# One program block in place of two in a hybrid encoder step on eight cores

## The chip, the cores and the metric

One Trainium2 chip, all eight cores, each with its own copy of one program. Core c computes 128 prompt positions and one decode request of 16 positions, so it owns 144 positions. The cores exchange nothing. The metric is the device time in microseconds of the slowest core.

## The reference, cut to what matters

One transformer layer (model width 1024, feed-forward width 4096) runs over 1024 prompt positions and over eight requests of 16 new positions with 256 cached ones. Four groups of four attention heads read one RMS-normed input, and their outputs are concatenated:

```python
xn = _rmsnorm(h, g_attn)
aq, ak, av, bq, bk, bv, cq, ck, cv, dq, dk, dv, dlogf = _project(xn, w_in, b_f)
# a: stick-breaking, b: sliding window with sinks, c: differential, d: forgetting attention
o = jnp.concatenate([a_out, b_out, c_out, d_out], axis=-1)
h = h + o @ w_out
hn = _rmsnorm(h, g_mlp)
h = h + jnp.square(jax.nn.relu(hn @ w_up)) @ w_down
h = h + jax.nn.sigmoid(h @ w_ple_gate) * (p_l @ w_ple_proj)
# y = _rmsnorm(h, g_final); the new keys, values and log gates are returned too
```

## The kernel before

Everything is laid out with features on the partitions. A list of steps, SCHED, is made once; each engine walks the same list and emits its own part of every step, so the list sets the order on each engine. The steps are: V, K, Q (value, key and query projections of a group), S, X, X2, X3 (scores and softmax of a head), T (turning the weights), O (weights times values), CN and HN (norm of the differential heads), PLE n (block n of p @ w_ple_proj, n from 0 to 7) and HALF n (block n of the output projection over the heads of groups A and C). The groups come in the order A, C, D, B. The attention steps of a group are merged into the projections of the next one; those of D and B run beside the projections of B and the PLE and HALF steps.

Order around the change, on TensorE: Q B 0, the last scores of D, Q B 1 (the last user of the normed input x; 16 rows of L1100), then O of D's heads 2 and 3 (L1243), PLE 0 (L1267), T of D (L1225), O of D's sample queries (L1254), HALF 0 (L1279), scores of B's heads 0 and 1 (L1185, L1187), PLE 1, scores of B's heads 2 and 3, HALF 1, and so on. Then come the last half of the output projection (L1601), up, down and gate (L1575, 64 weight tiles up to w_down) and the sums of squares (L1583).

On VectorE: the reading of Q B 1 out of PSUM (queries_out, L868), the weights of D's sample queries (L949, L951), two copies of O results (L969, L971), and for HALF 0 `h = projected + x_own` (L1015). The row maxima of B's scores (L912, L916) stand behind it. ScalarE follows with the exponentials (L745, L746) from which the score banks come free again. x_own (called xres in the code) is the residual input: 576 KB, loaded by one transfer (L1463), 144 fp32 a partition and feature block.

SyncE's queue carries the weights. The first 4-deep ring holds the tiles of the projections, and its last four loads (L1341) are two tiles of w_ple_proj and two of w_out, which wait for the splitting or the use of the tile that they replace; the last one waits for TensorE's Q B 1. A second ring of 12 tiles, x_own, h, the ple result and all the buffers of the MLP lie in the memory that x_hi, x_lo, x_own_normed, x_rstd and the split value weights used until then (it is freed by `early.close()`), so they may be written only after VectorE has read Q B 1.

The program makes sure of this with two blocks. CUT (L239) is the place in the list after Q B 1. The first block emits SCHED[:CUT], the second SCHED[CUT:] and all that follows. At the end of the first block (L1320) every engine waits until all five have come there, and jumps to its part of the second (L1460 and below). Helper names: `projected(eng, step)` waits until TensorE has finished a projection, `evacuated(eng, step)` until its result has been read out of PSUM.

Of the kernel before, what the change touches and what calls it, by code (L numbers as in the profile page):

```python
# [39 lines left out]
P = 128  # L40
D = 1024
KD = D // P
SEQ, DEC_S, PAST = 1024, 16, 256
SLOTS = SEQ // P
# [4 lines left out]
HD = 64  # L49
# [181 lines left out]
def encoder(nc, i, o):  # L231
    with ExitStack() as ctx:
# [3 lines left out]

        SCHED = schedule()
        PROJ = numbered(s for s in SCHED if s[0] in ("V", "K", "Q", "TAB", "F", "FT", "O", "PLE", "HALF", "HN"))
        CUT = 1 + SCHED.index(("Q", "B", 1))  # L239
        SPLITS = numbered(s for s in SCHED if s[0] == "W")  # L240
        SCORES = numbered(lane for s in SCHED if s[0] == "S" for lane in lanes_of(*s[1:]))
        TURNS = numbered(s for s in SCHED if s[0] == "T")
# [47 lines left out]
        with ExitStack() as mem, ExitStack() as early:  # L290
# [359 lines left out]
            def act_steps(act, steps):  # L650
# [108 lines left out]
                for step in steps:  # L759
# [7 lines left out]
                    elif kind == "W":  # L767
                        split(*step[1:])
                    elif kind == "V":
                        if step[1] != "A":  # L770
                            values_out(step)
                    elif kind == "E":
                        values_out(("V", "A", step[1]))
                    elif kind == "G":
                        gates()
                    elif kind == "FT":

                        projected(act, step)
                        nc.scalar.copy(fcum[0][64:65, :], slots[64:65, :]).then_inc(f_hi, 1)
                        for n in (1, 2):  # L780
                            nc.scalar.mul(fcum[n][64:65, :], slots[64:65, 0:fcum[n].shape[-1]], 0.0).then_inc(f_hi, 1)
                        for n, part in enumerate(fcum_banks(step)):
                            nc.scalar.mul(fcum[n][0:4, :], part, -1.0).then_inc(f_hi, 1)
                    elif kind == "PLE":
                        projected(act, step)
                        nc.scalar.copy(ple[:, step[1], :], bank(step)[:, 0:OWN]).then_inc(read_sem(step), 1)
                    elif kind == "X":
                        attend(step[1], step[2])
                    elif kind == "X3" and step[1] == "A":
                        u = step[2]  # L790
                        scores_read(act, "A", u)
                        nc.scalar.activation(probs("A", u), second("A", u), ACT.Exp).then_inc(weights["A"], 1)
                    elif kind == "T" and evacuator(step) == "scalar":
                        turned_out(step)
                    elif kind == "HN":
                        evacuated(act, step)
                        nc.scalar.activation(hn, hn, ACT.Ln).then_inc(h_ln, 1)
                        act.wait_ge(h_ln, 1)
                        nc.scalar.activation(hn, hn, ACT.Exp, scale=-0.5).then_inc(h_rstd, 1)
# [517 lines left out]
                    elif kind == "HN":  # L1317
                        sum_head_squares(step)

            with nc.Block() as block:  # L1320
                @block.sync
                def _(sp):
                    def x_chunk(c, k):
                        cols, k = slice(c * CH, c * CH + CH), slice(*k)
                        if c == 3:

                            sp.wait_ge(x_lo, KD)
                        sp.dma_start(xc[c][:, k, :], i["x_turned"].rearrange("p (k n) -> p k n", k=KD)[:, k, cols]).then_inc(x_rest if k.start else x_in[c], 16)

                    def x_rows(t):  # L1330
                        rows = P if t < SLOTS else DEC_S
                        if t >= 4 and t % 2:
                            sp.wait_ge(n_odd, (t - 4) // 2 + 1)
                        elif t >= 4:
                            sp.wait_ge(n_even, (t - 4) // 2 + 1)
                        sp.dma_start(work[0:rows, t % 4, :], i["x_rows"][t * P:t * P + rows, :]).then_inc(rows_in[t % 4], 16)
                    sp.dma_start(gains[:, :], i["gains"]).then_inc(gain_in, 16)
                    for n in range(IN_RING):
                        if n >= RING:
                            tile_used(sp, n - RING)  # L1340
                        sp.dma_start(ring[:, n % RING, :], tile_source(n)).then_inc(w_in[n % RING], 16)  # L1341

                        if n == 0:
                            x_chunk(0, (0, 4))
                        elif n == 1:
                            x_chunk(0, (4, KD))
                            for c in range(1, 4):
                                x_chunk(c, (0, KD))
                            for t in range(4):
                                x_rows(t)  # L1350
                            for lo, hi in PARTS:
                                sp.dma_start(const(lo, hi - lo), i["constants"][:, lo:hi]).then_inc(const_in, 16)
                        elif n == 2:
                            for t in range(4, SLOTS + 1):
                                x_rows(t)
                        elif n == 3:
                            sp.dma_start(pT[:, :, :], i["p_turned"].rearrange("p (k n) -> p k n", k=2)).then_inc(p_in, 16)

                @block.gpsimd
                def _(pool):  # L1360
                    pool_steps(pool, SCHED[:CUT])

                @block.scalar
                def _(act):
                    act.dma_start(oneh, i["onehot"]).then_inc(tab_in, 16)
                    act.dma_start(tab[:, :], i["rel_bias"]).then_inc(tab_in, 16)
                    nc.scalar.preload_act_table_set("sqrt_and_others")
                    act.dma_start(wf[:, :, :], i["w_gates"].rearrange("p (k c) -> p k c", k=KD)).then_inc(wf_in, 16)
                    act_steps(act, SCHED[:CUT])

                @block.vector
                def _(dve):
                    nc.vector.memset(ones[:, :], 1.0).then_inc(ready, 1)
                    for x in range(2):
                        nc.vector.memset(QT[x][:, :, OWN:QW], 0.0).then_inc(ready, 1)
                    nc.vector.memset(gx[:, :, :], 0.0).then_inc(ready, 1)
                    nc.vector.memset(xsum[:, SLOTS:SLOTS + 1], 1.0).then_inc(ready, 1)
                    nc.vector.memset(added["C"][:, :], 0.0).then_inc(ready, 1)
                    nc.vector.memset(halves[:, :], 0.0).then_inc(ready, 1)
                    dve.wait_ge(ready, 7)  # L1380
                    for half in range(2):
                        at = slice(HD * half, HD * half + HD)
                        nc.vector.memset(halves[at, at], 1.0).then_inc(ready, 1)
                    nc.vector.memset(added["B"][:, :], 0.0).then_inc(zero_done, 1)
                    dve_steps(dve, SCHED[:CUT])
# [74 lines left out]
            with nc.Block() as block:  # L1460
                @block.sync
                def _(sp):
                    sp.dma_start(xres[:, :, :], i["x_turned"].rearrange("p (k n) -> p k n", k=KD)[:, :, OWN0:TOK]).then_inc(res_in, 16)  # L1463
                    for n in range(IN_RING, len(TILES)):
                        if n - RING2 >= IN_RING:
# [28 lines left out]

                @block.scalar
                def _(act):
                    def own_root(x):
# [21 lines left out]

                @block.vector  # L1520
                def _(dve):
                    def own_mean(x):
# [37 lines left out]

                @block.tensor
                def _(pe):
                    def product_free(step):
                        n = LINEAR[step] - PRODUCTS
                        if n >= 0:
# [12 lines left out]
                    def add_squares(x, d):  # L1578
# [163 lines left out]
```

## Time and profile before

| | us |
|---|---|
| runs of the kernel | 457.88, 475.08, 510.82 (median 475.08) |
| profiled execution | 458.54 |
| its slowest core, first to last instruction (span) | 456.7 |
| spans of the eight cores | 447.5 to 456.7 |
| TensorE busy in the slowest core | 431.5 (94%) |
| VectorE, ScalarE, GpSimd busy | 156.0, 127.2, 50.8 |
| DMA, bytes moved | 71.60 MB, mean 157 GB/s |

Times in the rows below are microseconds from the start of the named core's span. Mean granted TensorE clock: 1.00 is 2.4 GHz, 0.50 is 1.2 GHz. Of the 458.54 us, 1.84 lie outside the slowest core's span.

### The profile page before, as it was taken

Reading aid. Unit: us, or ns where it says so; the run is one execution under the profiler, and the core shown is the slowest. Engines: PE = TensorE matmul, PEld = TensorE weight load, DVE = VectorE, ACT = ScalarE, POOL = GpSimd, SP = SyncE. Lnnn points to the kernel's source line nnn. Section 1 sums busy time; section 2 is a strip of 40 time slices with the busy share of each in tenths; the row PEclk is TensorE's granted clock in tenths of the full one; section 3 lists DMA queues with packets and bytes.
Section 4 is the critical chain, followed back from the end, with each engine's and each line's share of the span. In section 5 each row is a group of like instructions: output and inputs, shape, how many; then the busy total and the mean of one; then the engine's idle time right before and its main releaser. Section 6 shows DMA issues by size and latency. Waiting matters only on the chain. (4 is left out here: it accounts for less than half of the span.)

```text
span 456.7 us, 8254 instructions; the slowest of 8 cores (447.5 to 456.7 us)
## 1 busy us (share of the span) xinstructions
PE 431.5 (94%) x3491; PEld 404.2 (89%) x3491; DVE 156.0 (34%) x316; ACT 127.2 (28%) x275; POOL 50.8 (11%) x67
## 2 busy tenths in 40 slices
PE   8899799999999999999989987999999999999993
PEld 7899699898999888799977876999999999999992
DVE  3675445545453543224323416322111100000124
ACT  3664411736221434122235314313111100000022
POOL 0012735200122000100242000000000000000002
PEclk9999889999999999979999999999999999999998
DMA  7985977320025010000530169778887837888501
GB/s 194 275 266 129 291 206 213 123 84 0 14 98 191 4 46 1 15 1 2 193 113 6 42 151 335 277 216 239 277 273 256 276 118 271 279 242 308 189 1 52
DMA packets 25924, 71.60 MB, mean 157 GB/s; under 512 B 3648, under 2 KB 9896, under 8 KB 25888
## 3 DMA queue, kind: packets, MB, share of 16 engines
q1 hardware_dynamic: 22672, 64.79, 44.3%
q0 software_dynamic: 2976, 6.22, 4.9%
q8 instruction: 28, 0.46, 0.4%
q10 hardware_dynamic: 240, 0.07, 0.1%
q14 instruction: 8, 0.07, 0.0%
HBM read 69.43 MB, written 3.32 MB: 159 GB/s over the span
## 5 line engine op out<-in xcount | busy, mean ns | idle before, releaser
L1045 PE MATMUL projected<-w_values_hi,x_hi 128*128 128x256 f32 (+3 forms) x240 | 69.4, 289 | 4.2 <-DVE x_lo L806 2.4
L1047 PE MATMUL projected<-w_values_hi,x_lo 128*128 128x256 f32 (+3 forms) x240 | 67.4, 281 | 0.0
L1046 PE MATMUL projected<-w_values_lo,x_hi 128*128 128x256 f32 (+3 forms) x240 | 67.3, 281 | 0.0
L1575 PE MATMUL scores<-h_times_gain,weight_ring 128*128 128x144 f32 x512 | 63.3, 286 | 0.5 <-DVE h_times_gain L1534 0.5
L1575 PE MATMUL scores<-hidden,weight_ring 128*128 128x144 f32 x512 | 63.0, 286 | 0.8 <-ACT hidden L1509 0.8
L1575 PEld LDWEIGHTS scores<-hidden,weight_ring 128*128 128x128 f32 x512 | 62.8, 190 | 1.0 <-ACT hidden L1509 1.0
L1575 PEld LDWEIGHTS scores<-h_times_gain,weight_ring 128*128 128x128 f32 x512 | 62.9, 190 | 0.7 <-DVE h_times_gain L1534 0.7
L1045 PE MATMUL projected<-x_hi,w_keys_hi 128*128 128x260 f32 x192 | 56.6, 295 | 0.1
L1047 PE MATMUL projected<-x_hi,w_keys_lo 128*128 128x260 f32 x192 | 55.4, 288 | 0.0
L1046 PE MATMUL projected<-x_lo,w_keys_hi 128*128 128x260 f32 x192 | 55.3, 288 | 0.0
L1045 PEld LDWEIGHTS projected<-w_values_hi,x_hi 128*128 128x128 f32 (+1 forms) x240 | 42.1, 176 | 6.7 <-issue 2.9
L1046 PEld LDWEIGHTS projected<-w_values_lo,x_hi 128*128 128x128 f32 (+1 forms) x240 | 42.2, 176 | 0.8
L1047 PEld LDWEIGHTS projected<-w_values_hi,x_lo 128*128 128x128 f32 (+1 forms) x240 | 42.2, 176 | 0.7
L1045 PEld LDWEIGHTS projected<-x_hi,w_keys_hi 128*128 128x128 f32 x192 | 37.4, 195 | 0.4 <-DVE keys_turned L863 0.3
L1046 PEld LDWEIGHTS projected<-x_lo,w_keys_hi 128*128 128x128 f32 x192 | 37.5, 195 | 0.0
L1047 PEld LDWEIGHTS projected<-x_hi,w_keys_lo 128*128 128x128 f32 x192 | 37.4, 195 | 0.0
L1541 DVE SCALAR_TENSOR_TENSOR hidden_relu<-scores,rms 128x144 f32<-128x144 f32 x32 | 9.7, 307 | 47.7 <-PE scores L1575 47.7
L1512 ACT ACTIVATE x_own<-scores 128x144 f32<-128x144 f32 x8 | 2.3, 292 | 77.3 <-PE scores L1575 77.3
L1545 DVE TENSOR_TENSOR h_turned<-scores,h_turned 128x144 f32<-128x144 f32 x8 | 2.5, 308 | 61.3 <-PE scores L1575 61.3
L1509 ACT ACTIVATE hidden<-hidden_relu 128x144 f32<-128x144 f32 x32 | 10.2, 323 | 47.3 <-DVE hidden_relu L1541 47.3
L1489 POOL TENSOR_SCALAR x_own<-h_times_gain,gain_columns 128x144 f32<-128x144 f32 x2 | 1.5, 752 | 190.8 <-DVE h_times_gain L1552 190.8
L863 DVE TENSOR_TENSOR keys_turned<-projected,x_rstd 128x260 f32<-128x260 f32 (+1 forms) x21 | 9.0, 428 | 33.5 <-PE projected L1047 32.2
(241 smaller groups left out, 610.5 us busy)
## 6 DMA issues: line engine op xcount, KB each, us to landing
weight_ring<-w_up SPq DMA_DIRECT2D x32, 512.0 KB, 4.8
weight_ring<-w_down SPq DMA_DIRECT2D x32, 512.0 KB, 5.3
weight_ring<-w_v SPq DMA_DIRECT2D x8, 512.0 KB, 4.8
work<-x_rows SPq DMA_DIRECT2D x8, 512.0 KB, 11.2
weight_ring<-w_q SPq DMA_DIRECT2D x8, 512.0 KB, 8.0
weight_ring<-w_out SPq DMA_DIRECT2D x8, 512.0 KB, 10.3
weight_ring<-w_ple_gate SPq DMA_DIRECT2D x8, 512.0 KB, 6.0
weight_ring<-w_k SPq DMA_DIRECT2D x6, 512.0 KB, 8.3
```

Of the source, the lines that this page charges most:

```text
L863: nc.vector.tensor_tensor(KT[BUF[g]][:, j, lo:hi], bank(step)[:, 0:hi - lo], rstd[:, lo:hi], ALU.mult).then_inc(read_sem(step), 1)
L1045: nc.tensor.matmul(out, ah, bh, start=first, stop=False)
L1046: nc.tensor.matmul(out, ah, bl, start=False, stop=False)
L1047: return nc.tensor.matmul(out, al, bh, start=False, stop=last)
L1489: nc.gpsimd.tensor_scalar(sg[:, d, :], y[:, d, :], gains[:, G_FIN + d:G_FIN + d + 1], None, ALU.mult).then_inc(y_gain, 1)
L1509: nc.scalar.activation(hid[:, f, :], up[:, f % 4, :], ACT.Square).then_inc(hid_done, 1)
L1512: nc.scalar.activation(sg[:, d, :], product_bank(("gate", d)), ACT.Sigmoid).then_inc(product_read(("gate", d)), 1)
L1541: nc.vector.scalar_tensor_tensor(up[:, f % 4, :], product_bank(("up", f)), 0.0, r[:, 0, :], ALU.max, ALU.mult).then_inc(product_read(("up" ...
L1545: nc.vector.tensor_tensor(h[:, d, :], product_bank(step), h[:, d, :], ALU.add).then_inc(product_read(step), 1)
L1575: last = nc.tensor.matmul(product_bank(step), w[:, (k % KD) * P:(k % KD) * P + P], operand[:, k, :], start=k == 0, stop=k == blocks - 1)
```

## The change

There is one block instead of two. The meeting of the five engines after Q B 1, and each engine's jump to the second block, are gone. In their place SyncE waits for the reading of Q B 1 before it issues the x_own transfer, with the loads of the second ring behind it, and ScalarE waits for it before it writes the first ple block. VectorE needs no new wait: it reads Q B 1 itself and writes h after x_own has arrived. The step list, all shapes and all other waits stay as they were. The diff, cut:

```diff
@@ in the setup
-        CUT = 1 + SCHED.index(("Q", "B", 1))
@@ act_steps: the first ple projection of the step list
                     elif kind == "PLE":
                         projected(act, step)
+                        if step[1] == 0:
+                            evacuated(act, ("Q", "B", 1))
                         nc.scalar.copy(ple[:, step[1], :], bank(step)[:, 0:OWN]).then_inc(read_sem(step), 1)
@@ early.close() and every definition of the second block now stand ahead of the one block
+            early.close()
+            LINEAR = numbered([("out", d) for d in range(KD)] + [("up", f) for f in range(FF // P)]
...
             with nc.Block() as block:
                 @block.sync
                 def _(sp):
...
                         elif n == 3:
                             sp.dma_start(pT[:, :, :], i["p_turned"].rearrange("p (k n) -> p k n", k=2)).then_inc(p_in, 16)
 
-                @block.gpsimd
-                def _(pool):
-                    pool_steps(pool, SCHED[:CUT])
...
-                @block.tensor
-                def _(pe):
-                    pe.wait_ge(ready, 1)
-                    pe_steps(pe, SCHED[:CUT])
...
-            early.close()
...
-            with nc.Block() as block:
-                @block.sync
-                def _(sp):
+                    evacuated(sp, ("Q", "B", 1))
                     sp.dma_start(xres[:, :, :], i["x_turned"].rearrange("p (k n) -> p k n", k=KD)[:, :, OWN0:TOK]).then_inc(res_in, 16)
                     for n in range(IN_RING, len(TILES)):
...
-                    pool_steps(pool, SCHED[CUT:])
+                    pool_steps(pool, SCHED)
...
-                    act_steps(act, SCHED[CUT:])
+                    act_steps(act, SCHED)
...
-                    dve_steps(dve, SCHED[CUT:])
+                    dve_steps(dve, SCHED)
...
+                    pe.wait_ge(ready, 1)
...
-                    pe_steps(pe, SCHED[CUT:])
+                    pe_steps(pe, SCHED)
```

TensorE around the end of the first block, before (the names are those of PSUM and SBUF tensors; Q B 1 is the part that reads x_own_normed):

```order
L1100 MATMUL projected<-x_own_normed,weight_ring 128x144 [waits weights_in1,x_own_times_gain,projection_read1]
L1100 MATMUL projected<-x_own_normed,weight_ring 128x144 x7
L1320 UNCONDITIONAL_BRANCH
L1561 UNCONDITIONAL_BRANCH [waits barrier_Pool_Activation_PE_DVE_SP_release]
L1243 MATMUL projected<-weights_turned,values 64x128 [waits turn_read1,projection_read1,turn_read0,values_A_times_rstd,projection_read0]
L1243 MATMUL projected<-weights_turned,values 64x128 x15
L1267 MATMUL projected<-ple_inputs,weight_ring 128x144 [waits weights_in2,ple_inputs_in,projection_read1]
```

and of the change:

```order
L1101 MATMUL projected<-x_own_normed,weight_ring 128x144 [waits weights_in1,x_own_times_gain,projection_read1]
L1101 MATMUL projected<-x_own_normed,weight_ring 128x144 x7
L1244 MATMUL projected<-weights_turned,values 64x128 [waits turn_read1,projection_read1,turn_read0,values_A_times_rstd,projection_read0]
L1244 MATMUL projected<-weights_turned,values 64x128 x15
L1268 MATMUL projected<-ple_inputs,weight_ring 128x144 [waits weights_in2,ple_inputs_in,projection_read1]
```

The two branches and the wait for all engines are gone from TensorE; the same matmuls follow each other with the waits that they had.

SyncE at the same place, before:

```order
L1341 DMA weight_ring<-w_ple_proj 128x1024 [waits weights_split] x2
L1341 DMA weight_ring<-w_out 128x1024 [waits projection_full] x2
L1320 UNCONDITIONAL_BRANCH
L1461 UNCONDITIONAL_BRANCH [waits barrier_Pool_Activation_PE_DVE_SP_release]
L1463 DMA x_own<-x_turned 128x8x144
L1468 DMA weight_ring<-w_out 128x1024 x6
L1468 DMA weight_ring<-w_up 128x1024 x6
```

and of the change:

```order
L1407 DMA weight_ring<-w_ple_proj 128x1024 [waits weights_split] x2
L1407 DMA weight_ring<-w_out 128x1024 [waits projection_full] x2
L1426 DMA x_own<-x_turned 128x8x144 [waits projection_read1]
L1431 DMA weight_ring<-w_out 128x1024 x6
L1431 DMA weight_ring<-w_up 128x1024 x6
```

SyncE's wait for all engines has become the wait projection_read1, for VectorE's reading of Q B 1; the x_own transfer stands behind the second w_out tile as before.

## Rows read from the trace of the kernel before

**Rows 1.** Cores: span and mean granted TensorE clock of three of the eight.

```profile
core 0: 456.7 us, clock 0.982
...
core 4: 456.4 us, clock 0.981
core 5: 448.6 us, clock 0.993
```

**Rows 2.** Timeline, TensorE, core 0: start, duration, instruction, [idle before <-releaser].

```profile
263.00 2.21 PE L1100 MATMUL projected<-x_own_normed,weight_ring 128*128 128x144 f32 x16
266.41 1.97 PE L1243 MATMUL projected<-weights_turned,values 128*64 128x128 f32 x32 [1.20 <-PEq L1320]
...
270.96 1.25 PE L1279 MATMUL projected<-heads_turned,weight_ring 128*128 128x144 f32 x8
...
273.74 0.65 PE L1267 MATMUL projected<-ple_inputs,weight_ring 128*128 128x144 f32 x4
276.67 0.70 PE L1185 MATMUL scores<-keys_turned,queries_turned 64*128 64x256 f32 x4 [2.28 <-ACT work L746]
```

**Rows 3.** Timeline, VectorE, core 0.

```profile
265.24 0.31 DVE L868 SCALAR_TENSOR_TENSOR queries_turned<-projected,x_rstd 128x144 f32<-128x144 f32 x1 [1.61 <-PE projected L1100]
266.01 0.16 DVE L949 RECIPROCAL row_recip<-row_sums 128x1 f32<-128x1 f32 x1 [0.46 <-PEq L1320]
...
274.31 0.31 DVE L1015 TENSOR_TENSOR h_turned<-projected,x_own 128x144 f32<-128x144 f32 x1 [3.04 <-DMA x_own<-x_turned]
```

**Rows 4.** Timeline, SyncE's queue, core 0: merged issues, waits between them included.

```profile
259.88 5.69 SPq L1341 DMA_DIRECT2D weight_ring<-w_out  x2
265.98 0.55 SPq L1463 DMA_DIRECT2D x_own<-x_turned  x1
```

**Rows 5.** Chain that ended last, core 0, in order: start, duration, what.

```profile
265.98 8.24 DMA x_own<-x_turned
...
277.37 1.06 PE scores L1187 x4
278.43 0.98 PE projected L1279 x8
...
307.73 58.81 PE scores L1575 x480
...
367.29 63.00 PE scores L1575 x512
```

**Rows 6.** Busy time by stretch, core 0; last: PEclk, DMA share, GB/s.

```profile
266.00:267.00 1.00, 0.59 (x11) 0.62 (x13) 0.53 (x2) 0.00 (x0) 0.00 (x0) 1.00 1.32 66
267.00:268.00 1.00, 1.00 (x24) 1.00 (x22) 0.00 (x0) 0.00 (x0) 0.00 (x0) 1.00 0.39 127
268.00:269.00 1.00, 1.00 (x13) 0.83 (x9) 0.29 (x1) 0.00 (x0) 0.00 (x0) 1.00 0.93 327
269.00:270.00 1.00, 0.39 (x4) 0.10 (x2) 0.00 (x0) 0.80 (x3) 0.00 (x0) 1.00 0.77 126
```

**Rows 7.** The x_own line, core 5: issue time, and time to landing.

```profile
L1463 SPq DMA_DIRECT2D x_own<-x_turned x1: 550/550/550, 258.8 to 258.8; - x1
...
DMA to landing us min/median/max: 6.2/6.2/6.2
```

**Rows 8.** Chain that ended last, core 5.

```profile
266.35 0.44 DVE row_max_no_sink L912
```

**Rows 9.** Busy time by stretch, core 4, as in rows 6.

```profile
272.00:275.00 3.00, 0.32 (x3) 0.33 (x4) 2.20 (x10) 1.55 (x7) 0.00 (x0) 1.00 1.00 314
...
276.00:279.00 3.00, 3.00 (x12) 2.79 (x11) 1.17 (x4) 1.49 (x6) 0.00 (x0) 0.50 0.97 299
```

**Rows 10.** Chain that ended last, core 4.

```profile
275.38 1.71 PE scores L1187 x4
277.09 1.92 PE projected L1279 x8
```

**Rows 11.** Waits of TensorE, core 4, 255 to 310: total, times, longest.

```profile
PE scores L1185 <- ACT work L746: 3.2, 1, 3.2
```

More of the change, by code:

```diff
@@ L1318, in pe_steps @@
                         sum_head_squares(step)
-            with nc.Block() as block:
-                @block.sync
-                def _(sp):
[L1323 to L1357, printed above, removed]
-                @block.gpsimd
-                def _(pool):
-                    pool_steps(pool, SCHED[:CUT])
[L1363 to L1385, printed above, removed]
-                @block.tensor
-                def _(pe):
-                    pe.wait_ge(ready, 1)
-                    pe_steps(pe, SCHED[:CUT])
@@ L1462, in _, with x_chunk, x_rows @@
                 def _(sp):
+                    def x_chunk(c, k):
+                        cols, k = slice(c * CH, c * CH + CH), slice(*k)
+                        if c == 3:
+                            sp.wait_ge(x_lo, KD)
+                        sp.dma_start(xc[c][:, k, :], i["x_turned"].rearrange("p (k n) -> p k n", k=KD)[:, k, cols]).then_inc(x_rest if k.start else x_in[c], 16)
+                    def x_rows(t):
+                        rows = P if t < SLOTS else DEC_S
+                        if t >= 4 and t % 2:
+                            sp.wait_ge(n_odd, (t - 4) // 2 + 1)
+                        elif t >= 4:
+                            sp.wait_ge(n_even, (t - 4) // 2 + 1)
+                        sp.dma_start(work[0:rows, t % 4, :], i["x_rows"][t * P:t * P + rows, :]).then_inc(rows_in[t % 4], 16)
+                    sp.dma_start(gains[:, :], i["gains"]).then_inc(gain_in, 16)
+                    for n in range(IN_RING):
+                        if n >= RING:
+                            tile_used(sp, n - RING)
+                        sp.dma_start(ring[:, n % RING, :], tile_source(n)).then_inc(w_in[n % RING], 16)
+                        if n == 0:
+                            x_chunk(0, (0, 4))
+                        elif n == 1:
+                            x_chunk(0, (4, KD))
+                            for c in range(1, 4):
+                                x_chunk(c, (0, KD))
+                            for t in range(4):
+                                x_rows(t)
+                            for lo, hi in PARTS:
+                                sp.dma_start(const(lo, hi - lo), i["constants"][:, lo:hi]).then_inc(const_in, 16)
+                        elif n == 2:
+                            for t in range(4, SLOTS + 1):
+                                x_rows(t)
+                        elif n == 3:
+                            sp.dma_start(pT[:, :, :], i["p_turned"].rearrange("p (k n) -> p k n", k=2)).then_inc(p_in, 16)
+                    evacuated(sp, ("Q", "B", 1))
                     sp.dma_start(xres[:, :, :], i["x_turned"].rearrange("p (k n) -> p k n", k=KD)[:, :, OWN0:TOK]).then_inc(res_in, 16)
@@ L1496, in _ @@
                 def _(act):
+                    act.dma_start(oneh, i["onehot"]).then_inc(tab_in, 16)
+                    act.dma_start(tab[:, :], i["rel_bias"]).then_inc(tab_in, 16)
+                    nc.scalar.preload_act_table_set("sqrt_and_others")
+                    act.dma_start(wf[:, :, :], i["w_gates"].rearrange("p (k c) -> p k c", k=KD)).then_inc(wf_in, 16)
                     def own_root(x):
@@ L1521, in _ @@
                 def _(dve):
+                    nc.vector.memset(ones[:, :], 1.0).then_inc(ready, 1)
+                    for x in range(2):
+                        nc.vector.memset(QT[x][:, :, OWN:QW], 0.0).then_inc(ready, 1)
+                    nc.vector.memset(gx[:, :, :], 0.0).then_inc(ready, 1)
+                    nc.vector.memset(xsum[:, SLOTS:SLOTS + 1], 1.0).then_inc(ready, 1)
+                    nc.vector.memset(added["C"][:, :], 0.0).then_inc(ready, 1)
+                    nc.vector.memset(halves[:, :], 0.0).then_inc(ready, 1)
+                    dve.wait_ge(ready, 7)
+                    for half in range(2):
+                        at = slice(HD * half, HD * half + HD)
+                        nc.vector.memset(halves[at, at], 1.0).then_inc(ready, 1)
+                    nc.vector.memset(added["B"][:, :], 0.0).then_inc(zero_done, 1)
                     def own_mean(x):
```

## The prediction, made before the changed kernel ran

> **What bounds the kernel now.** I read four views: the cores, the timelines of the engines around the meeting at L1320, the chain that ended last, and the busy time by stretch with its DMA columns. The cores come first, because the time is that of the slowest. Cores 0 and 4 take 456.7 and 456.4 us, core 5 only 448.6 [rows 1]. A gain counts only if cores 0 and 4 have it too, so the sum is made on core 0 and the others serve as bounds. TensorE is busy for 94% of core 0's span. The late part is one stretch of matmuls after the other: 58.81 us from 307.73 and 63.00 from 367.29 stand whole in the chain that ended last, with 0.75 us between them [rows 5]. Whatever is won or lost before 300 us thus reaches the end at full size.
>
> Around the meeting the timeline of TensorE has two gaps [rows 2]. Q B 1 ends at 263.00 + 2.21 = 265.21, and the next matmul starts at 266.41 with 1.20 us of idle time before it, released at L1320: this is the meeting. The second gap comes 7 us later: PLE 1 ends at 273.74 + 0.65 = 274.39, and the scores of B's heads 2 and 3 start at 276.67, after 2.28 us. They wait for ScalarE (L746), ScalarE for the row maxima of VectorE, and VectorE stood still for 3.04 us until x_own had landed [rows 3]. HALF 0, the other input of that addition, had long been there: 270.96 + 1.25 = 272.21 [rows 2]. The chain that ended last says the same: on core 0 it begins with the 8.24 us of the x_own transfer, issued at 265.98 and landed at 274.22 [rows 5], and does not pass through TensorE's first gap at all. Two waits thus stand in a row, and the later one is set by a transfer. The question of this change is how much earlier x_own lands.
>
> **What the change removes.** *TensorE.* Its 1.20 us [rows 2] go whole. What O of D's heads 2 and 3 needs is there: its bank was free and its weights turned before Q B 1 ended, or the gap would have another releaser. All up to PLE 1 moves 1.20 us ahead. Nothing in between is late for it: the last weights of D are made by VectorE, which itself starts up to 0.46 us earlier [rows 3], and have 2 us until TensorE turns them. Then TensorE stands before the same scores at 273.19 in place of 274.39. Unless x_own lands earlier, the second gap grows from 2.28 to 3.48 us and the gain on the path is zero.
>
> *VectorE.* It reads Q B 1 from 265.24 to 265.55 and goes on at 266.01 [rows 3]. Its 0.46 us vanish into the 3.04 us for which it waits later. ScalarE and GpSimd have nothing ready at the meeting, so they win nothing. ScalarE's added wait is for 265.55; its first ple block needs PLE 0, which ends about 2 us after that. It costs nothing, and behind it on ScalarE stand only turns of D that come still later.
>
> *SyncE.* The last w_out issue of the first ring ends at 259.88 + 5.69 = 265.57 [rows 4], and the reading for which the new wait stands ends at 265.55 [rows 3]. The x_own issue moves from 265.98 to some 265.6, by at most 265.98 - 265.57 = 0.41 us. Behind it on the queue are six w_out and then the w_up tiles, which move with it; TensorE needs none of them before 280 us.
>
> **How much earlier x_own lands.** This term the trace doesn't state, so I bound it. If a landing always came 8.24 us after the issue, it would move by the whole 0.41 us. The lower bound is zero: the transfer stands behind the second w_out tile, whose issue hangs on Q B 1 and doesn't move. The stretches speak for zero [rows 6]. From 266 to 269 the DMA engines moved 66 + 127 + 327 = 520 KB, which is one w_out tile (512 KiB, 524 thousand bytes). At 269 the rate falls to 126 GB/s while the engines are still 0.77 busy, which is how a transfer in pieces of 576 bytes must look beside one in pieces of 4 KB. So x_own's data began to flow 3 us after its issue, when w_out was through. An issue 0.41 us sooner would wait 0.41 us longer. I take 0.
>
> The Trainium skill (page "DMA: Bandwidth & Descriptors", section on queues, rings and completion order) says that a queue's descriptors are consumed in ring order on each DMA engine. By that rule the landing stays at 274.22; without it the sum would be 0.41 us lower. The trace agrees, by the 520 KB ahead of the fall in rate.
>
> **Sum.** -1.20 on TensorE, +1.20 in the gap behind it, 0 for x_own, 0 for the rest: 458.54 + 0 = 458.5 us, against the profiled execution (span 456.7 and 1.84 outside). Cores like core 5 do win: there x_own lands at 258.8 + 6.2 = 265.0 [rows 7], ahead of the scores that let the row maxima start at 266.35 [rows 8]. With the addition to h (0.3 us) between them, the maxima could start at 265.3, about 1.0 us earlier. But that core has 8.1 us to spare.
>
> The median of the runs shown is 475.08 us, 16.5 above the profiled execution, and runs of this one program go from 457.88 to 510.82. My sum knows nothing of that spread; it belongs to the low end.
>
> **Rivals.**
> 1. *The meeting's cost comes through on the slow cores.* The DMA engines were 1.32 busy at only 66 GB/s from 266 to 267 [rows 6], while on core 5 x_own landed 6.2 us after its issue, 2.0 sooner than on core 0. Something holds up the first pieces of w_out just as five engines jump to new code. If the jumps do it and it goes with them, x_own lands up to 2.0 us sooner, and since TensorE is 1.20 us ahead by then, the row maxima can follow it. That gives 458.54 - 2.0 = 456.5 at most; I put this case at the size of the meeting, 1.20 us, or 457.3. Against it: core 5 meets and jumps too, without the delay. The Trainium skill (page "Runtime: NRT & Kernel Launch", section "Instruction fetch mechanics") says that a taken branch outside the prefetched pages forces a fetch of instructions. By that rule this case would be the likelier one; the trace doesn't bear it out on core 5, which jumped as well and had its 6.2 us [rows 7].
> 2. *The longer gap costs TensorE's clock: slower.* Core 4 shows it. It waits 3.2 us before the same scores [rows 11], with 0.32 us busy from 272 to 275, and then runs at 0.50, which is 1.2 GHz, from 276 to 279 [rows 9]. The price stands in the chain: 1.71 for L1187 and 1.92 for L1279 [rows 10] against 1.06 and 0.98 on core 0 [rows 5], together +1.6 us. Core 0 waits 2.28 us at full clock; the change makes it 3.48, past core 4's. If its clock falls as there, the time is 458.54 + 1.6 = 460.1 us. It decides once core 0's gap is over about 3 us. Against it: the total idle time doesn't grow, it is only put together, and core 4, which has the loss already, sits 0.3 us below core 0. The Trainium skill (page "TensorE: Matmul & The Clock Gate", section on HAM oscillation) says that waits for DMA between bursts of matmuls make TensorE fall back to the lower clock. Core 4 agrees, core 0 so far doesn't.
> 3. *x_own follows its issue after all:* 458.54 - 0.41 = 458.1 us.
>
> **How the numbers follow.** Forecast (no change, or the 0.41 of rival 3): 0.62. Rival 1: 0.18. Rival 2: 0.15. The rest, 0.05, is for what I don't see. Within the forecast's own case the time is 457.5 to 460.0, since two quiet runs of one program already differ by 0.66 (457.88 and 458.54). The range begins at 456.5, the bound of rival 1. Upward, rival 2 asks for 461; it reaches to 476 because the median of a few runs of the unchanged program was 475.08, and a few runs of the next may lie the same way. About 2% (9.2 us) is what a measurement of this kernel can tell from no change. No case reaches it: faster would need eight times the meeting, and slower would need about as much loss again as core 0 has from its clock in the whole span, (1 - 0.982) x 456.7 = 8.2 us [rows 1]. Hence 0.02 faster, 0.95 within 2%, 0.03 slower.
>
> **What would show it.** In the changed profile TensorE should have no gap behind Q B 1, and the gap before the scores of B's heads 2 and 3 should be about 3.5 us on cores that waited 2.3 (4.4 where it was 3.2). The issue of x_own should come 0.3 to 0.4 us after Q B 1 ends where it was 0.77, and its time to landing should be 0.4 us longer, so that the landing stays 9.0 us behind the end of Q B 1 (274.22 - 265.21). If that distance falls to 8.6, rival 3 holds, if to 7 or so, rival 1. A clock of 0.50 behind the gap on core 0 means rival 2. The forecast is wrong if the slowest core's stretch from the end of Q B 1 to the end changes by more than half a microsecond at equal clock.

## The result, and the profile after

| | before | changed |
|---|---|---|
| median of 20 runs each | 457.11 us | 459.01 us |
| lowest run | 455.48 | 457.1 |
| ratio of the two, 95% interval | | 1.0035 [1.002, 1.0049] |
| profiled execution | 458.54 | 458.01 |
| span of its slowest core | 456.7 (core 0) | 456.2 (core 3) |

The ratio says 1.6 us slower (0.0035 x 457.11), far inside 2%. The forecast was no change. Ratios, mean clocks and mean spans here leave out executions, or single dies, that ran at a lower clock as a whole, whatever the kernel. Two more comparisons of the same two kernels stand among the experiments.

The cores of the changed kernel, answering to [rows 1]:

```profile
core 0: 448.0 us, clock 0.995
...
core 3: 456.2 us, clock 0.982
core 4: 446.1 us, clock 0.991
```

Timeline of TensorE on core 3, now the slowest (start, duration, instruction, idle time before it), answering to [rows 2]:

```profile
259.75 2.21 PE L1101 MATMUL projected<-x_own_normed,weight_ring 128*128 128x144 f32 x16
261.88 1.97 PE L1244 MATMUL projected<-weights_turned,values 128*64 128x128 f32 x32
...
269.21 0.65 PE L1268 MATMUL projected<-ple_inputs,weight_ring 128*128 128x144 f32 x4
273.30 1.23 PE L1186 MATMUL scores<-keys_turned,queries_turned 64*128 64x256 f32 x4 [3.44 <-ACT work L745]
```

Q B 1 ends at 261.96, and O of D's heads follows without a gap. The scores of B's heads 2 and 3 (from here on **B23**) start at 273.30, after 3.44 us of idle time, 11.34 us behind Q B 1; before it was 276.67 - 265.21 = 11.46 [rows 2]. Their four L1186 rows took 0.70 us then and take 1.23 now.

VectorE and SyncE's queue on core 3, answering to [rows 3, 4]:

```profile
262.22 0.15 DVE L950 RECIPROCAL row_recip<-row_sums 128x1 f32<-128x1 f32 x1
...
270.95 0.31 DVE L1016 TENSOR_TENSOR h_turned<-projected,x_own 128x144 f32<-128x144 f32 x1 [4.21 <-DMA x_own<-x_turned]
```

```profile
256.62 5.69 SPq L1407 DMA_DIRECT2D weight_ring<-w_out  x2
262.36 0.55 SPq L1426 DMA_DIRECT2D x_own<-x_turned  x1
```

VectorE's wait for x_own has grown from 3.04 to 4.21 us. The issue comes 0.40 us behind Q B 1 (0.77 before). The chain that ended last, answering to [rows 5]:

```profile
262.36 8.50 DMA x_own<-x_turned
...
273.30 1.23 PE scores L1186 x4
274.52 2.00 PE scores L1188 x4
276.53 1.92 PE projected L1280 x8
278.45 0.96 PE projected L1268 x4
...
307.20 58.81 PE scores L1555 x480
...
366.75 63.00 PE scores L1555 x512
```

x_own lands at 270.86, 8.90 us behind Q B 1 (9.01 before). From the start of B23 to the 480 matmuls it is now 307.20 - 273.30 = 33.90 us, where core 0 before took 307.73 - 276.67 = 31.06. That is 2.84 us more, and nothing else in the stretch from Q B 1 to the end of the span has grown: 456.2 - 261.96 = 194.24 us against 456.7 - 265.21 = 191.49, so +2.75, of which -0.12 is B23's earlier start. The reason stands in the stretches of core 3 (last columns: PEclk, DMA share, GB/s):

```profile
269.80:273.20 3.40, 0.06 (x1) 0.00 (x0) 1.83 (x8) 1.38 (x7) 0.00 (x0) 0.89 0.91 292
273.20:275.00 1.80, 1.70 (x5) 1.03 (x6) 0.73 (x4) 0.17 (x1) 0.00 (x0) 0.50 1.08 339
275.00:281.00 6.00, 6.00 (x36) 5.45 (x34) 2.77 (x12) 2.37 (x9) 0.00 (x0) 0.64 0.97 341
```

Behind the gap TensorE is granted 0.50 (1.2 GHz). A mean of 0.64 over the 6 us from 275 means 0.50 for 0.36 x 6 / 0.5 = 4.3 of them, and 0.89 over the gap that the clock had fallen 0.11 x 3.4 / 0.5 = 0.75 us before its end. In stretches of half a microsecond it stood at 0.50 for 6.8 us in all, 6.0 of them behind B23's start; half of that, 3.0 us, is about the 2.84 found in the chain. That the slowest core's span is nonetheless 0.5 us shorter than before comes from the part ahead of Q B 1, which ends 3.25 us sooner (261.96 against 265.21) on this core of this execution.

Core 4 of the same execution is the other kind, in its chain:

```profile
257.20 6.45 DMA x_own<-x_turned
...
266.10 0.70 PE scores L1186 x4
...
297.12 58.81 PE scores L1555 x480
```

x_own landed early, B23 came 9.30 us behind Q B 1 after a gap of 1.39, at full clock, and 31.02 us lie between it and the 480 matmuls. And core 0 kept the full clock behind a gap as long as core 3's: its chain has B23 at 267.94 and the 480 matmuls at 299.00, 31.06 us apart, as in the kernel before.

All eight cores, before and changed (us; the landing is good to 0.1 us; the gap is the idle time before B23; "low" is how long the clock stood at 0.50 from that gap on):

| core | 0 | 1 | 2 | 3 | 4 | 5 | 6 | 7 |
|---|---|---|---|---|---|---|---|---|
| before: x_own lands behind Q B 1 | 9.0 | 8.8 | 7.8 | 9.7 | 9.9 | 6.9 | 7.5 | 7.6 |
| gap | 2.28 | 2.14 | 1.25 | 3.02 | 3.20 | 1.26 | 1.25 | 1.26 |
| low | | 3.4 | | | 3.4 | | | |
| changed: x_own lands | 8.9 | 8.9 | 6.7 | 8.9 | 6.9 | 8.9 | 8.1 | 9.1 |
| gap | 3.40 | 3.47 | 1.25 | 3.44 | 1.39 | 3.48 | 2.62 | 3.64 |
| low | | 3.4 | | 6.8 | | | | 6.8 |

### The profile page after: what moved, and what is told of

Read it like the earlier page. It is cut to its first block, busy times and chain, and to the rows that moved or that the text cites. A ratio compares the mean times of both kernels' runs of the same rounds, so it can differ in the third digit from the quotient of the medians.

```text
span 456.2 us, 8244 instructions; the slowest of 8 cores (446.1 to 456.2 us)
## 1 busy us (share of the span) xinstructions
PE 431.7 (95%) x3491; PEld 403.7 (88%) x3491; DVE 156.4 (34%) x316; ACT 127.3 (28%) x275; POOL 50.7 (11%) x67
## 4 chain that ended last, share of the span: by engine, by line
PE 77%; DMA 8%; DVE 5%; ACT 4%; issue 3%; SPq 2%; POOL 1%; DVEq 0%; ACTq 0%; POOLq 0%
PE scores L1555 31%; PE projected L1046 8%; PE projected L1048 8%; PE projected L1047 8%; PE scores L1199 3%; PE projected L1101 3%; DMA weight_ring<-w_k 3%; PE turned L1226 2%; PE projected L1244 2%; DMA x_own<-x_turned 2%; DMA keys_turned<-x_turned 2%; PE scores L1581 2%; PE projected L1280 2%; DVE w_values_lo L851 1%; DMA work<-x_rows 1%
## 6 DMA issues: line engine op xcount, KB each, us to landing
work<-x_rows SPq DMA_DIRECT2D x8, 512.0 KB, 10.3
```

## The experiments

All kernels compute the reference in full. Where one says so, it adds work whose result nobody reads. "Theory 1" in the texts below is rival 2 of the prediction: the joined gap makes TensorE's clock fall more often and for longer.

**The idle time split again.** One block, but TensorE waits behind Q B 1 for a reciprocal of 104 columns on VectorE (unused work), about as long as it used to wait in the meeting:

```diff
                         queries_out(step)
+                        if step == ("Q", "B", 1):
+                            evacuated(dve, step)
+                            nc.vector.reciprocal(hg[:, 0, 0:104], ones[:, 0:104]).then_inc(padded, 1)
...
                         queries(step)
+                        if step == ("Q", "B", 1):
+                            pe.wait_ge(padded, 1)
```

> One block, but TensorE alone is held about 1.2 us behind Q B 1 (it waits for a reciprocal of 104 columns that VectorE adds behind its reading of Q B 1; the result is not used). The idle time is split again as before, 1.2 and 2.3 us, while SyncE, ScalarE and GpSimd stay free of the meeting. Theory 1, the clock: the joined gap of 3.4 to 3.6 us makes TensorE's clock fall more often and for longer; then the time goes back to that of the kernel before, ratio 0.998 to 1.001. Rival, the new order of the queues: the x_own issue and the loads behind it 0.4 us sooner, or the code without a jump, cost the 1.6 us; then the ratio stays 1.0035.

No ratio came of it. TensorE on core 0:

```profile
263.40 1.97 PE L1247 MATMUL projected<-weights_turned,values 128*64 128x128 f32 x32 [1.24 <-DVE h_times_gain L999]
...
274.58 0.88 PE L1189 MATMUL scores<-keys_turned,queries_turned 64*128 64x256 f32 x4 [3.20 <-ACT work L745]
```

The first gap is back (1.24 us), but x_own came late on this core and the second gap is 3.20 long all the same. On cores 0 to 5 the second gaps were 3.20, 1.26, 1.78, 1.71, 1.25 and 2.89; the clock fell behind the two long ones, for 3.4 us each. This fits theory 1 but doesn't test it, since x_own's landing set the gap and not my edit.

**The gap filled.** One block; ahead of B23 TensorE does 10 or 24 matmuls of ones into a free bank (unused work):

```diff
                     elif kind == "S":
+                        if step == ("S", "B", 2):
+                            m = 1 + TURNS["T", "D", SAMPLE, 0]
+                            turn_read(pe, m - 2)
+                            for _ in range(10):
+                                nc.tensor.matmul(TB[m % 2][:, 0:P], ones[:, :], ones[:, :], start=True, stop=True)
                         scores(step)
```

> One block, with 10 matmuls of 128x128 on constants into a free PSUM bank ahead of the scores of B's heads 2 and 3, about 1.25 us at full clock; their results are not used. The gap on cores with a late x_own shrinks from 3.5 to 2.2 us, and nothing waits longer, since even the cores with the shortest gap have 1.25 us. Theory 1: clock as in the kernel before, ratio 0.998 to 1.001. Rival: ratio stays 1.0035.

> As the run with 10 matmuls, but with 24, about 3.0 us: the gap on late cores shrinks to 0.5 us; cores with a gap of 1.3 us are held up by 1.7 us, which brings them to the pace of the late ones. Theory 1: still less clock lost than in the kernel before, ratio 0.995 to 1.000 by the slowest core. Rival: 1.0035 or more, because added work can only delay.

TensorE on core 0, with 10 (first) and with 24:

```profile
267.69 2.39 PE L1313 MATMUL turned<-ones 128*128 128x128 f32 x20
```

```profile
269.32 5.52 PE L1313 MATMUL turned<-ones 128*128 128x128 f32 x48
274.77 0.70 PE L1186 MATMUL scores<-keys_turned,queries_turned 64*128 64x256 f32 x4
```

Each matmul took 0.23 to 0.24 us, nearly twice what I had reckoned, so both fillers were too long. Ten left gaps of 2.1 to 2.3 us on three late cores, and behind two of these (2.31 us each) the clock fell, behind 2.13 it didn't. The ratio is 0.999 [0.993, 1.0049]. Twenty-four covered every gap; the clock fell on none of the eight cores, but B23 came 13.19 us behind Q B 1 on all, and the ratio is 1.0023 [0.9969, 1.0077]. Neither ratio decides between theory 1 and its rival (1.0035), since both intervals hold it. The mean clock of all cores rose to 0.990 and 0.990, from 0.9867 of the changed kernel. With TensorE busy through the gap the clock stayed up on all eight cores; the time this gave back was spent on the filler.

**x_own ahead of the w_out tile.** One block; on SyncE's queue x_own is issued before the last tile of the first ring:

```diff
                     for n in range(IN_RING):
+                        if n == IN_RING - 1:
+                            evacuated(sp, ("Q", "B", 1))
+                            sp.dma_start(xres[:, :, :], ...).then_inc(res_in, 16)
...
-                    evacuated(sp, ("Q", "B", 1))
-                    sp.dma_start(xres[:, :, :], ...).then_inc(res_in, 16)
```

> One block, with the x_own transfer issued ahead of the second w_out tile instead of behind it. If the landing is set by the tile ahead of it in the queue, it comes 2 us sooner: 6.3 to 7.0 us behind the end of Q B 1 in place of 8.9, the scores of B's heads 2 and 3 start at 9.2 to 9.4 us in place of 11.4, and the gap falls to 1.3 us. Theory 1: 2.1 us of path and the clock loss are both saved, ratio 0.991 to 0.996. Rival (the cost lies elsewhere): 2.1 us of path saved from the slower kernel, ratio 0.998 to 1.000. If x_own is slow by itself and not by the tile ahead, it lands at 8.4 or later and little changes.

x_own landed 4.8 to 5.6 us behind Q B 1 on five cores, but 8.3, 7.5 and 8.4 on cores 0, 4 and 6, with nothing ahead of it on its queue. The x_own line on core 0 (issue time, then time to landing), and the stretch behind its gap of 2.87 us:

```profile
L1407 SPq DMA_DIRECT2D x_own<-x_turned x1: 551/551/551, 261.7 to 261.7; - x1
...
DMA to landing us min/median/max: 8.0/8.0/8.0
```

```profile
271.00:277.50 6.50, 5.39 (x18) 4.42 (x19) 2.75 (x12) 2.67 (x12) 0.00 (x0) 0.53 0.99 318
```

The tile ahead thus accounts for part of the landing: five cores came at 5.6 or sooner, and none of 24 of the changed kernel before 6.2. On three cores something else holds the transfer (core 0's DMA engines had stood still until its issue, and moved only 48 to 110 GB/s in each microsecond from 264 to 267). Their gaps are 2.87, 2.07 and 2.91 us, and the clock fell behind the first and the last. The slowest core is one of these: 0.9994 [0.9908, 1.0079].

**The changed kernel twice more.** To see how steady its ratio and its gaps are, without an edit:

> The changed kernel once more, beside the others of this call. Ratio 1.002 to 1.005 as measured; the mean granted clock of its undisturbed cores 0.986 to 0.987, against 0.989 to 0.990 in the kernel before. If the first measurement was chance, both are the same.

> The changed kernel for the third time, for the size of the effect: 1.0035 and 0.9991 so far. Theory 1: between 1.000 and 1.004, with a mean clock of 0.986 to 0.988.

0.9991 [0.996, 1.0023] and 1.0019 [0.9987, 1.005]. The loss of the first comparison, 1.0035, is thus the largest of three: they go from a gain of 0.1% to a loss of a third of a per cent, and two of the intervals hold 1. The gaps before B23 were 4.24, 1.26, 3.65, 3.43, 4.89, 1.26, 3.43, 1.26 in the one profile and 1.25, 3.47, 3.28, 1.29, 1.25, 4.31, 2.89, 3.70 in the other. Over the three profiles of the changed kernel, 24 cores: behind 15 gaps of 2.89 us or more the clock fell 11 times, ten times for 6.8 us and once for 3.4; behind nine gaps of 2.62 or less it never fell. Before, four of eight gaps were over 2.1, and the clock fell behind two of them (2.14 and 3.20, not 2.28 and 3.02), for 3.4 us each. Of the low time of the 24 cores 59.6 us lay behind B23's start, where TensorE works and half of it is lost: 59.6 x 0.5 / 24 = 1.2 us a core, against 2 x 3.4 x 0.5 / 8 = 0.4 before. The mean clock agrees: 0.9867 +- 0.0003 over 308 cores of the changed kernel, 0.9886 +- 0.0002 over 400 of the one before (standard errors, from all comparisons together). The mean span didn't grow with it: 452.24 +- 0.20 against 452.66 +- 0.14, a difference of 0.42 +- 0.25. That the early cores' gain makes up for the falls there is argued: B23 comes 1.1 to 1.2 us sooner on them. The metric is the slowest core, and the losses lie on the late cores.

**The wait moved out of the way.** HALF 0's addition of x_own on VectorE goes behind the row maxima of B's heads 0 and 1, which need nothing of it; once in one block, once in two:

```diff
                     elif kind == "X":
                         attend(step[1], step[2])
+                        if step == ("X", "B", 1):
+                            half_out(("HALF", 0))
                     elif kind == "HALF":
-                        projected(dve, step)
-                        if step[1] == 0:
-                            dve.wait_ge(res_in, 16)
-                        nc.vector.tensor_tensor(h[:, step[1], :], bank(step)[:, 0:OWN], xres[:, step[1], :], ALU.add).then_inc(read_sem(step), 1)
+                        if step[1]:
+                            half_out(step)
```

> One block, and VectorE adds x_own to HALF 0 behind the row maxima of B's heads 0 and 1 instead of ahead of them; the bank of HALF 0 is wanted again only for HALF 1. The maxima no longer wait for x_own. Theory 1: the scores of B's heads 2 and 3 start 9.2 us behind the end of Q B 1 on every core (11.3 to 11.5 on the late ones of the changed kernel), the gap is 1.3 us on all, no core loses its clock behind it, ratio 0.990 to 0.995, mean clock 0.990 or more. Rival: the cost of the one block lies elsewhere, then this gives 2.2 us from 1.0035, that is 0.998 to 0.999.

> Two blocks, with the same later addition. The meeting is then on the path: the scores of B's heads 2 and 3 start 10.4 us behind the end of Q B 1 (9.2 with one block). Both theories: ratio 0.994 to 0.998. Between this and the same with one block lies what the meeting is worth where nothing covers it, 1.1 to 1.2 us by theory 1; if one block costs something of its own elsewhere, the two are equal or the one block is slower.

TensorE, then VectorE, on core 0 of the one-block kernel:

```profile
271.05 0.70 PE L1192 MATMUL scores<-keys_turned,queries_turned 64*128 64x256 f32 x4 [1.25 <-ACT work L745]
```

```profile
268.91 0.42 DVE L913 TENSOR_REDUCE row_max_no_sink<-scores 128x1 f32<-128x256 f32 x1 [2.24 <-PE scores L1194]
...
270.75 0.31 DVE L969 TENSOR_TENSOR h_turned<-projected,x_own 128x144 f32<-128x144 f32 x1 [0.69 <-DMA x_own<-x_turned]
```

The same row of TensorE on core 0 of the two-block kernel, where Q B 1 ends at 259.38:

```profile
269.78 0.70 PE L1191 MATMUL scores<-keys_turned,queries_turned 64*128 64x256 f32 x4 [1.26 <-ACT work L746]
```

The maxima start as soon as the scores are there, and x_own is awaited behind them. The gap is 1.25 to 1.27 us on all eight cores of both kernels, whenever x_own lands (6.4 to 9.2 us behind Q B 1 in one block, 7.1 to 10.3 in two), and the clock falls on none. One block: 0.9898 [0.9865, 0.9932], median 453.27 us. Two blocks: 0.9946 [0.9919, 0.9973]. With the transfer out of the path the meeting shows at full size: B23 comes 9.16 to 9.18 us behind Q B 1 in one block and 10.36 to 10.40 in two, 1.2 us apart. The ratios differ by 0.0048, some 2.2 us, but the intervals overlap (0.9919 to 0.9932), so of the two measures of the meeting the 1.2 us in the traces is the firm one.

**x_own first, in two blocks.** The order of the edit above, with the meeting kept:

> Two blocks, with x_own issued in the first block ahead of the second w_out tile. It lands 5 to 8.4 us behind the end of Q B 1 as with one block, so that few cores wait for it after the meeting: scores of B's heads 2 and 3 at 10.4 us on most. Ratio 0.995 to 1.000; the mean clock at least that of the kernel before, 0.990. If x_first with one block (gaps of 2.9 us left on some cores) loses clock and this does not, the length of the gap decides.

0.9982 [0.9952, 1.0013]. TensorE and SyncE on core 0:

```profile
264.90 2.47 PE L1243 MATMUL projected<-weights_turned,values 128*64 128x128 f32 x25 [2.46 <-PEq L1385]
```

```profile
262.81 0.55 SPq L1406 DMA_DIRECT2D x_own<-x_turned  x1
263.40 0.66 SPq L1409 DMA_DIRECT2D weight_ring<-w_out  x1
```

The meeting now costs TensorE 2.38 to 2.46 us, since SyncE comes to it only after it has issued x_own and the w_out tile (until 264.06). And here the clock fell behind the meeting itself: on cores 0, 2, 3 and 6 it stood at 0.50 for 3.4 us each, on the other four not at all, with gaps of 2.38 to 2.46 in both groups. The row above shows it: 25 of the 32 instructions of O took 2.47 us, where all 32 take 1.97 at full clock. B23 comes 13.1 to 13.3 us behind Q B 1 on these four and 11.6 to 11.7 on the others, though its own gap is 1.26 on all. The forecast of a mean clock of 0.990 missed for this reason: it is 0.9875 +- 0.0004, against 0.9888 +- 0.0003 before in the same comparison. So a single gap of 2.4 us is long enough to cost the clock on half of the cores, with no wait for x_own in it.

**Joined, split, filled, at a fixed length.** The fillers, the late addition and the new order of transfers also change when things happen. Here the base is the one-block kernel with the late addition, whose gap x_own doesn't set, and TensorE is held until GpSimd has done products of a chosen size (unused work). Joined: 1152 and 290 columns behind PLE 1. Split: 310 behind Q B 1 and 920 behind PLE 1. Filled: 16 matmuls of ones ahead of B23, as above, and no hold.

```diff
+            HOLDS = {('PLE', 1): (1152, 290)}                        (joined)
+            HOLDS = {('Q', 'B', 1): (310,), ('PLE', 1): (920,)}      (split)
...
+                    elif step in HOLDS:
+                        evacuated(pool, ("Q", "B", 1))
+                        projected(pool, step)
...
+                        held_back(HOLDS[step][-1]).then_inc(padded, 1)
...
+                        if step == ("S", "B", 2):
+                            pe.wait_ge(padded, len(HOLDS))
```

> A controlled form of the question, on the one-block kernel with the later addition of x_own (every gap there 1.3 us). TensorE is held ahead of the scores of B's heads 2 and 3 until GpSimd has done two multiplications of unused data, 1152 and 290 columns, started when PLE 1 is done: one gap of about 3.5 us on every core, those scores at about 11.4 us behind the end of Q B 1. Theory 1: a gap of this length costs about three cores in four their full clock behind it, mostly for about 6.5 us, which is 3.3 us of time; ratio 1.000 to 1.006, mean clock 0.986 to 0.988. Rival (the length of a single gap doesn't matter, only the sum of idle time): equal to the split run within 0.1%.

> The same idle time in two pieces: TensorE held for about 1.2 us behind Q B 1 and until about 2.2 us behind PLE 1, with the scores of B's heads 2 and 3 at the same 11.4 us. Theory 1: as in the kernel before, a fall of some 3.4 us on about half of the cores or fewer, 1.7 us of time; ratio 0.998 to 1.001, mean clock 0.988 to 0.990, and 0.2 to 0.5% below the joined run. Rival: equal to it.

> The same kernel with 16 matmuls of 128x128 on constants in the gap, at the 0.22 us each that the run with 24 showed: the scores of B's heads 2 and 3 at about 11.4 us again, but with TensorE busy. Their results are not used. Theory 1: no core loses its clock behind them; ratio 0.994 to 0.997, mean clock 0.990 or more. Rival (the time is set by when those scores start, not by the clock): equal to the split and the joined run.

TensorE on core 3, joined, split and filled:

```profile
264.05 0.65 PE L1289 MATMUL projected<-ple_inputs,weight_ring 128*128 128x144 f32 x4
267.77 1.22 PE L1207 MATMUL scores<-keys_turned,queries_turned 64*128 64x256 f32 x4 [3.06 <-POOL h_times_gain L508]
```

```profile
260.86 1.97 PE L1265 MATMUL projected<-weights_turned,values 128*64 128x128 f32 x32 [1.19 <-POOL h_times_gain L508]
...
270.75 0.70 PE L1207 MATMUL scores<-keys_turned,queries_turned 64*128 64x256 f32 x4 [1.92 <-POOL h_times_gain L508]
```

```profile
267.35 3.73 PE L1319 MATMUL turned<-ones 128*128 128x128 f32 x32
271.01 0.70 PE L1192 MATMUL scores<-keys_turned,queries_turned 64*128 64x256 f32 x4
```

And the stretch behind B23 on core 3 of the joined (first) and of the split kernel:

```profile
267.50:273.50 6.00, 5.73 (x20) 4.73 (x21) 2.63 (x11) 1.50 (x6) 0.21 (x1) 0.50 1.00 306
```

```profile
270.00:280.00 10.00, 8.85 (x77) 7.67 (x78) 6.65 (x26) 3.64 (x16) 0.70 (x1) 1.00 1.00 338
```

| | gaps | B23 behind Q B 1 | cores that lost the clock | ratio to before |
|---|---|---|---|---|
| joined | 3.06 | 10.97 | 8 of 8 | 1.0003 [0.9979, 1.0028] |
| split | 1.18 + 1.92 | 11.08 | 0 of 8 | 0.9945 [0.9917, 0.9973] |
| filled | none | 11.41 | 0 of 8 | 0.9968 [0.9938, 0.9999] |

The same idle time, 3.1 us in all, costs the clock on every core in one piece (3.4 us long on five cores, 6.8 on three; behind B23's start 35.3 us over the eight, or 35.3 x 0.5 / 8 = 2.2 us a core) and on none in two. Joined is 0.0058, or 2.6 us, slower than split with intervals apart, although its B23 comes 0.11 us earlier. The mean clock over all cores goes the same way: 0.9848 joined, 0.9885 split, 0.9899 filled (standard errors up to 0.0006). With the same sum of idle time it was the length of a single gap that decided. The split kernel isn't the kernel before, though: its longer gap is 1.92 us, while the kernel before had 2.14 to 3.20 on its late cores and did lose the clock on two of them. The step from eight falls to none is thus larger than what the change itself makes.

## Why the prediction was wrong, step by step

- **TensorE's 1.20 us go, and the gap behind grows by as much**: shown. No gap behind Q B 1; 3.40 to 3.64 us before B23 on five cores. Taken by itself the move gains nothing on a late core, as reckoned (11.34 against 11.46).
- **SyncE and the issue of x_own**: shown; 0.40 us behind Q B 1 on all eight cores, where 0.3 to 0.4 was forecast.
- **x_own lands no earlier**: shown within what can be told. 8.90 us behind Q B 1 on core 3; 8.30 as the mean of eight cores, 8.39 before. By the rule of ring order in the Trainium skill (page "DMA: Bandwidth & Descriptors", section on queues, rings and completion order) x_own stays behind the w_out tile, and the kernel with x_own first agrees: five cores landed at 4.8 to 5.6. The reading of [rows 6], that the stretch of low rates ahead of x_own's data was the w_out tile, is not shown: with x_own first, core 0 had such a stretch too.
- **ScalarE's added wait and VectorE's 0.46 us cost and bring nothing**: VectorE's is shown, since its wait for x_own went from 3.04 to 4.21 us; ScalarE's cost appears nowhere, as B23's distance to Q B 1 on core 3 is 11.34 where 11.46 stood.
- **Cores like core 5 win about 1.0 us**: shown, at 1.1 to 1.2; B23 at +9.16 to +9.30 on cores with an early x_own, +10.4 before.
- **"0 for the rest" in the sum**: this is the step that failed. The rest was TensorE's clock. It cost 2.84 us on core 3, and falls of this kind followed 11 of 15 long gaps. By the prediction's own sign, a stretch from Q B 1 to the end that changes by more than half a microsecond at equal clock, the sum holds: core 0, which kept its clock, has 448.0 - 256.62 = 191.4 us there, before 191.5. Core 3's 194.2 is the clock.
- **Rival 2**, which named this, was given 0.15, too little for what three of eight cores then showed. The argument against it, that "the total idle time doesn't grow, it is only put together", doesn't help: with equal idle time, joined and split differ by eight falls to none. The sign it named, a clock of 0.50 behind the gap on core 0, didn't come on core 0 but on cores 1, 3 and 7; behind gaps of 3.4 to 3.5 us the clock fell on some cores and not on others, so the reading of one core couldn't decide it. Its price was short as well: 1.6 us was read from core 4's fall of 3.4 us, while ten of the eleven in the changed kernel lasted 6.8, of which 4.1 to 6.5 us behind B23's start cost 2.0 to 3.2 us each. Its point of decision, "about 3 us", held roughly in the changed kernel (none up to 2.62, most from 2.89), but core 1 before fell behind 2.14 us, two cores with ten fillers behind 2.3, and four with x_own first in two blocks behind 2.4. The Trainium skill (page "TensorE: Matmul & The Clock Gate", section on HAM oscillation) says that waits for DMA between bursts make TensorE fall back; the 11 of 15 agree, core 0 with its 3.40 us at full clock doesn't.
- **Rival 1** (the jumps delay the transfers) fell: the landing didn't move towards 7 on the late cores, and with no jump at all x_own still landed 8.3, 7.5 and 8.4 us behind Q B 1 on three cores of the kernel with x_own first. The rule of the Trainium skill on taken branches (page "Runtime: NRT & Kernel Launch", section "Instruction fetch mechanics") is not what holds up x_own here.
- **Rival 3** (0.41 us sooner) isn't settled. Over 24 cores of one block the landing came 8.2 us behind Q B 1, over 16 of two blocks 8.5, each mean with an error of 0.3 and single cores from 6.2 to 10.4.
- **The size**: 458.5 us was forecast and 459.01 measured, with the kernel before at 457.11 in the same comparison. That the two times lie so close is luck: the sum starts from an execution of the kernel before that was 1.4 us above the median of that comparison, and this hides most of the loss. The other two comparisons put the change at 0.9991 and 1.0019. That the clock falls more often is shown; that the metric loses is shown only by the first comparison. Why the losses count for so little in the metric is not shown: the change costs about 1.2 us of clock a core where the kernel before lost 0.4, it gives about 1.2 us back wherever x_own comes early, and the metric takes one core of eight.

## What to carry to other kernels

A wait that is removed ahead of a later wait doesn't vanish but joins it, and one long idle stretch of TensorE can cost its clock where two short ones don't; so before you call such a move free, read the granted clock behind each gap, on every core and not on one. The cure was not at the place of the change: find the instruction in whose queue position others wait for a transfer (here one addition of 0.31 us ahead of the row maxima) and put it behind those that don't need it. Only then did removing the meeting bring B23 forward on every core, by 1.2 us: 0.9898 of the time before, against 0.9946 with the meeting kept.

## What the runs showed of the hardware

- TensorE's falls to 1.2 GHz behind a gap came in two lengths, 3.4 us and 6.8 us and nothing between, even on different cores of one execution with gaps of equal length (3.06 us: five and three cores).
- Behind a gap of 2.38 to 2.46 us the clock fell on four of eight cores, behind 3.06 on eight of eight in one kernel, while gaps of 3.02 and 3.40 in others passed without a fall. Here no gap of 1.92 us or less was followed by a fall.
- The same transfer of 576 KB, with nothing of its queue still moving ahead of it, took from 4.4 to 8.0 us from issue to landing on different cores of one execution. What holds it on some was not found.
- A matmul of 128x128 by 128x128 in fp32 took 0.23 us at full clock (3.73 us for 16), listed as two instructions each.
- A meeting of all engines cost TensorE 1.13 to 1.20 us with SyncE's queue as in the kernel before, and 2.38 to 2.46 when SyncE had two transfers to issue ahead of it.
